# Weight subtractions in one place in the last scan round, 20 products moved, and 512-column gate and up products in the first feed-forward block

**Trace summary.** One profiled execution on the slowest core, in us unless ns is written; L12 is line 12 of the kernel. 1 busy time (PEld: TensorE's weight loads), 2 busy tenths in 40 slices (PEclk: granted clock), 3 DMA queues, 4 the chain that ended last, 5 costly groups with the idle time before them and its releaser, 6 DMA issues.

```text
span 1125.6 us, 33139 instructions; the slowest of 8 cores (1110.9 to 1125.6 us)
## 1 busy us (share of the span) xinstructions
PE 988.1 (88%) x14510; PEld 852.8 (76%) x14510; DVE 639.3 (57%) x999; ACT 548.5 (49%) x1044; POOL 267.8 (24%) x277
## 2 busy tenths in 40 slices
PE   3999999999578878878777778999999999799997
PEld 2857777877466666666666657899999989589997
DVE  2792114223266877878878563666556665546553
ACT  3233335332166766767667471454444453445553
POOL 0000110013225454445454322032223210200000
PEclk9999999999689999999999888999999999899999
DMA  8422343431212112021022322265555543357992
GB/s 248 147 77 94 150 151 149 150 121 57 66 40 78 46 37 70 12 78 51 32 79 55 110 66 99 82 205 180 187 188 178 180 157 97 129 188 256 330 326 81
DMA packets 45039, 141.41 MB, mean 126 GB/s; under 512 B 4768, under 2 KB 6944, under 8 KB 44896
## 3 DMA queue, kind: packets, MB, share of 16 engines
q1 hardware_dynamic: 39360, 119.29, 32.9%
q0 software_dynamic: 5392, 19.89, 4.5%
q10 hardware_dynamic: 144, 0.11, 0.0%
HBM read 121.97 MB, written 17.30 MB: 124 GB/s over the span
## 4 chain that ended last, share of the span: by engine, by line
PE 67%; issue 14%; DVE 6%; POOL 6%; ACT 5%; DMA 1%; DVEq 0%; POOLq 0%; ACTq 0%
PE ps L757 64%; POOL SP L725 3%; PE ps L918 2%; DMA h<-xT 1%; DVE Wc L1974 1%; POOL XT L719 1%; POOL Kc L715 1%; ACT XT L1557 1%; POOL T L694 1%; ACT XT L1554 1%; DVE y L2116 1%; DVE X L1970 1%; DVE T L2022 1%; DVE cwl L2071 1%; ACT T L1618 0%
## 5 line engine op out<-in xcount | busy, mean ns | idle before, releaser
L1657 ACT ACTIVATE cwh<-ring 128x1024 fp32r<-128x1024 f32 x108 | 112.3, 1055 | 101.6 <-PE ps L757 101.5
L757 PE MATMUL ps<-xhl,cwh 128*128 128x256 f32 x768 | 139.7, 284 | 1.9 <-DVE xhl L2134 1.9
L2071 DVE TENSOR_TENSOR cwl<-ring,cwh 128x1024 fp32r<-128x1024 f32 x86 | 103.7, 1223 | 56.5 <-ACT cwh L1657 53.7
L757 PEld LDWEIGHTS ps<-xhl,cwh 128*128 128x128 f32 x768 | 119.9, 192 | 2.7 <-issue 2.6
L757 PE MATMUL ps<-xhl,cwl 128*128 128x256 f32 x384 | 108.6, 283 | 0.0
L746 POOL TENSOR_TENSOR cwl<-ring,cwh 128x1024 fp32r<-128x1024 f32 x22 | 52.9, 2406 | 154.6 <-ACT cwh L1657 154.6
L725 POOL TENSOR_SCALAR SP<-S,pend 128x64 f32<-128x64 f32 x112 | 61.5, 549 | 116.0 <-DVE S L1987 98.4
L1835 DVE TENSOR_TENSOR wl<-wst,wh 128x1024 fp32r<-128x1024 f32 x16 | 21.8, 1359 | 117.8 <-ACT wh L1440 114.9
L757 PE MATMUL ps<-xh,wh 128*128 128x512 f32 x256 | 81.8, 401 | 0.0
L757 PE MATMUL ps<-xl,wh 128*128 128x512 f32 x256 | 79.4, 391 | 0.0
L757 PE MATMUL ps<-xh,wl 128*128 128x512 f32 x256 | 78.9, 389 | 0.0
(11 more groups left out here) (261 smaller groups left out, 2348.5 us busy)
## 6 DMA issues: line engine op xcount, KB each, us to landing
ring<-wt SPq DMA_DIRECT2D x134, 512.0 KB, 4.7
wst<-wt SPq DMA_DIRECT2D x26, 512.0 KB, 3.8
craw<-wt SPq DMA_DIRECT2D x26, 512.0 KB, 6.0
kv_scratch<-ost POOLq DMA_DIRECT2D x16, 512.0 KB, 3.1
wa_scratch<-ost POOLq DMA_DIRECT2D x16, 512.0 KB, 2.9
T<-wa_scratch SPq DMA_DIRECT2D x16, 256.0 KB, 5.0
vin<-kv_scratch SPq DMA_DIRECT2D x16, 256.0 KB, 3.5
T_b<-wa_scratch SPq DMA_DIRECT2D x16, 256.0 KB, 3.3
```

Of the source, the lines that this page charges most:

```text
L757: return pe.matmul(o, a, b, start=start, stop=stop, skip_group_check=True)
L1657: act.activation(c_hi_tile(n), loaded_tile(n), ACT.Copy).then_inc(cw_hi, 1)
L2071: dve.tensor_tensor(c_lo_tile(n), loaded_tile(n), c_hi_tile(n).bitcast(F32), ALU.subtract).then_inc(cw_lo, 1)
```

**Old kernel.**

| | before |
|---|---|
| median of 3 runs | 1131.44 us (1128.51 to 1204.33) |
| profiled execution, its own time | 1127.4 us |
| its span, slowest core | 1125.6 us (cores 1110.9 to 1125.6) |
| TensorE busy (PE) | 988.1 us, 88% |
| VectorE busy (DVE) | 639.3 us, 57% |
| ScalarE busy (ACT) | 548.5 us, 49% |
| GpSimd busy (POOL) | 267.8 us, 24% |
| chain that ended last | PE 67%, issue 14%, DVE 6%, POOL 6%, ACT 5% |
| first feed-forward block in that chain | TensorE without a break, 184.56 us from 727.30 |

**Computes.**

```python
def swiglu_ffn(x, w_gate_up, w_down):
    h = x @ w_gate_up
    gate, up = h[..., :D_FF], h[..., D_FF:]
    return (jax.nn.silu(gate) * up) @ w_down
...
for i in range(DEPTH):
    h = rmsnorm(x, norm_g[i, 0])
    h = rwkv7_time_mix(h, ...) if i % 2 == 0 else swa_sink_attention(h, ...)
    x = x + rmsnorm(h, norm_g[i, 1])
    h = swiglu_ffn(rmsnorm(x, norm_g[i, 2]), ffn_w_gate_up[i], ffn_w_down[i])
    x = x + rmsnorm(h, norm_g[i, 3])
```

**Patch.** A gate or up tile of the first feed-forward block now takes two products for each step: one of 512 columns, with the activations' hi and lo parts side by side, into a whole bank, and one of 256 columns. VectorE adds the bank's two halves with a `tensor_reduce` into `y`, once for gate and once for up in each round, and ScalarE's Silu and VectorE's product read the sums from there. In the last scan round the subtractions 4 to 7 are all done at `mW3` (before: at `mW3`, `X3`, `mW4` and `X4`), and 4 more products stand behind `PS6`, 8 behind `AS` and 8 behind `yt`.

```diff
--- before.py
+++ after.py
@@ -537,7 +537,7 @@
 
 
 
-        WO_BEHIND = {"BX": 6, "PS0": 6, "PS1": 6, "PS2": 6, "PS3": 6, "PS4": 6, "PS5": 6, "PS6": 4, "Y": 28}
+        WO_BEHIND = {"BX": 6, "PS0": 6, "PS1": 6, "PS2": 6, "PS3": 6, "PS4": 6, "PS5": 6, "PS6": 8, "AS": 8, "Y": 28, "yt": 8}
 
         EARLY = {n: n for n in range(WBUF)}
 
@@ -1188,6 +1188,11 @@
 
                 return mm(o, raw_tile(n)[:, kt * P:kt * P + P], b, first)
 
+            def both_parts(bank, n, kt):
+
+                mm(banks(bank), c_hi_tile(n)[:, kt * P:kt * P + P], xhl[:, kt, :, :].rearrange("p a b -> p (a b)"), kt == 0, False)
+                return mm(banks(bank)[:, 0:NA], c_lo_tile(n)[:, kt * P:kt * P + P], xhl[:, kt, 0, :], False, kt == KT - 1)
+
             def wait_weights(n):
                 if in_two[n]:
                     wait_split(pe, n)
@@ -1270,7 +1275,7 @@
                             for kt in range(KT):
                                 wait_n(i, kt)
                                 for up in range(2):
-                                    ins = three(banks(up)[:, 0:NA], n_c + up, kt, xhl[:, kt, 0, :], xhl[:, kt, 1, :], kt == 0, False)
+                                    ins = both_parts(up, n_c + up, kt)
                                     if kt == KT - 1:
                                         ins.then_inc(cw_used, 1)
                             n_c += 2
@@ -1280,7 +1285,7 @@
                             if f >= 2:
                                 pe.wait_ge(up_r, f - 1)
                             for kt in range(KT):
-                                ins = three(banks(bank)[:, 0:NA], n_c, kt, xhl[:, kt, 0, :], xhl[:, kt, 1, :], kt == 0, False)
+                                ins = both_parts(bank, n_c, kt)
                             ins.then_inc(cw_used, 1)
                             n_c += 1
                     if f >= 1:
@@ -1725,10 +1730,15 @@
                         n += 1
                         if L == 1 and f >= 1:
                             turned(f - 1)
-                        act.wait_ge(cw_used, n)
+                        if L == 0:
+                            act.wait_ge(rk_r, NHP + f + 1)
+                            gate = y[:, f % 2, :]
+                        else:
+                            act.wait_ge(cw_used, n)
+                            gate = banks(f % 2)[:, 0:w]
                         if f >= 2:
                             act.wait_ge(up_r, FT * L + f - 1)
-                        act.activation(sg[:, f % 2, 0:w], banks(f % 2 if L else 2 * f % 4)[:, 0:w], ACT.Silu).then_inc(sg_r, 1)
+                        act.activation(sg[:, f % 2, 0:w], gate, ACT.Silu).then_inc(sg_r, 1)
 
                         c_round(n + WBUF)
                         n += 1
@@ -2084,7 +2094,10 @@
                     step("zl", NR - 3)
                 if j < NR:
                     step(e, j)
-                elif e in WO_LO:
+                elif e == WO_LO[4]:
+                    for n in range(4, KT):
+                        c_lo(n)
+                elif e in WO_LO[:4]:
                     c_lo(WO_LO.index(e))
 
             def y_pair(i, m, bank, w):
@@ -2152,10 +2165,19 @@
                 w = NA if L == 0 else OWN
                 for f in range(FT + 1):
                     if f < FT:
+                        if L == 0:
+                            dve.wait_ge(cw_used, n + 1)
+                            if f >= 2:
+                                dve.wait_ge(sg_r, f - 1)
+                            dve.tensor_reduce(y[:, f % 2, :], banks(2 * f % 4).rearrange("p (h a) -> p a h", h=2), AX_X, ALU.add).then_inc(rk_r, 1)
                         c_lo(n + WBUF)
                         n += 1
                         dve.wait_ge(cw_used, n + 1)
-                        o = banks(f % 2)[:, OWN:NA] if L else banks((2 * f + 1) % 4)
+                        if L == 0:
+                            own.link(dve.tensor_reduce(y[:, 2 + f % 2, :], banks((2 * f + 1) % 4).rearrange("p (h a) -> p a h", h=2), AX_X, ALU.add))
+                            o = y[:, 2 + f % 2, :]
+                        else:
+                            o = banks(f % 2)[:, OWN:NA]
                         dve.wait_ge(sg_r, FT * L + f + 1)
                         dve.tensor_tensor(hid[:, f % 2, 0:w], sg[:, f % 2, 0:w], o[:, 0:w], ALU.mult).then_inc(up_r, 1)
                         c_lo(n + WBUF)
```

**After the run.** Run time went down by 0.58%.

| | before | after |
|---|---|---|
| median | 1127.13 us (11 runs, 1124.17 to 1204.33) | 1124.21 us (11 runs, 1117.85 to 1193.41) |
| ratio after / before | | 0.9942, 95% interval 0.9919 to 0.9965 |
| profiled execution, its own time | 1127.4 us | 1117.85 us |
| its span, slowest core | 1125.6 us | 1116.1 us |

The medians hold runs disturbed by a lower clock on a die (two of the 11 of before, five of the 11 of after), and the ratio is taken from the others. 0.58% of 1127 us is 6.5 us (3.9 to 9.1). The kernel is faster, by less than 2%.

The account below looks back on a forecast made before the run. TensorE was taken to bound the kernel in the first feed-forward block. From 1131.4 us, 4 us off for the block and 3 for the last scan round gave 1124.4 us, range 1118 to 1130.

Parts of the forecast that it names:

- The sum, 4 us in the block and 3 in the front: Whole kernel: 4 us saved in the first feed-forward block, about 3 us by the last scan round's moved subtractions and products.
- The change takes away one product and its load per step: Gate and up tiles of the first feed-forward block: 512 + 256 columns for 3 x 256, saving 3 to 5 us.
- its last term: Block step cost: 0.230 + 0.119 = 0.349 us for 3 x 0.119 = 0.357 us, over 352 steps.
- the timeline's rounding: Block step: with the rounding of the timeline's times, the saving was taken as 0.008 to 0.014 us a step.
- VectorE has room for 44 reductions: Block: reductions of 0.68 us add 1.4 us to a round of about 8.4 us, of which 5.2 are used; they fit.
- The strongest way to the other side: Block: reductions take 1.7 us each or are stretched, VectorE's round reaches 8.6 us, above TensorE's 8.4; kernel near 1136 us.
- The moved subtractions are worth a third to a half of 3.7 us: Last scan round: three 1.22 us subtractions move into VectorE's idle time before the state updates; a third to half on the chain.
- the 20 products 2.4, some of it given back: Last scan round: 20 products of 0.119 us fill TensorE's gaps, 2.4 us, partly given back where they delay a state update.

Follow-up runs that it names:

- the last two experiments: Whole change with products grouped in 8s by width: 1150.48 us, 0.9947 of the kernel before; whole change without the 44 reductions: block 185.3 and 185.0 us, cores 0 and 1.

**Why the prediction was right, and where it was wrong.**

The main cause of the outcome: the kernel became 0.58% faster, 6.5 us (interval 3.9 to 9.1), and the traces account for 6.2 of them. 3.7 us come from the last scan round and the output projection behind it: 2.4 are 20 products of 0.12 us taken out of the tail, 0.95 a stretch at half clock that is gone, and 0.3 a shorter chain of updates. 2.6 us come from the feed-forward block. With only the scan round changed the kernel took 0.9945 of before, with only the block changed 0.9976, and each part changed the length of its own stretch (46.9 to 43.2 us; 187.7 to 185.1 us, means of 8 cores).

- **The sum, 4 us in the block and 3 in the front (the last scan round and what follows up to the block), 7 in all.** Measured 6.5. The total was nearer than its terms: the block gave less and the front more. The predicted 1124.4 us is beside the median of 1124.21, but that is partly chance: the forecast stood on 1131.4 us for the kernel before, the median of three runs, whose median over 11 is 1127.13, and from there its 7 us would have given 1120.1. The difference was forecast well, and a part of that is luck too: 1 us in the front came from a clock that the forecast did not have, and it about made up for what the block fell short.
- **"The change takes away one product and its load per step", 3 to 5 us, say 4.** The mechanism was right, the size was off: 2.6 us. The step that failed is its last term, 0.230 + 0.119 us against 3 x 0.119. In the block a 512-column product is followed after 0.236 us, a 256-column one after 0.117, so a step takes 0.353 us, against 3 x 0.120 = 0.360: 7 ns over 352 steps is 2.5 us. The forecast took the 0.230 us from a stage where 512-column products follow one another. It took 0.119 from 336 products in 40 us, a count that holds three which only reach into the stretch: 333 start in it, 0.120 us each. These errors nearly cancelled, and its own difference, 8 ns a step or 2.8 us, was close; the 4 us came from widening it to 14 ns for the timeline's rounding. With the 512- and the 256-column products in groups of 8 the step took 349.5 ns and the block 183.9 us, 3.8 under before: most of the shortfall against 4 us goes with taking the two widths by turns at every product. That kernel ran on another chip, where two cores kept the full clock; without the reductions, the block took 185.0 and 185.3 us on those cores, as with the whole change on its own chip.
- **VectorE has room for 44 reductions.** This held. One took 0.69 us (0.68 was taken), VectorE went from 24.8 to 30.7 us busy of 40, and with the reductions left out the block took 185.0 to 185.3 us, as with them. The strongest way to the other side, reductions of 1.7 us or stretched beside GpSimd, did not happen. In the block VectorE's `hhl` subtraction of 256 columns took 2.25 us where it ran beside GpSimd's subtraction of 2.41 us, and 0.42 in the three rounds where it did not. The Trainium skill, "SBUF — State Buffer", section "Who interferes with whom", says that a VectorE `tensor_tensor` with both inputs in SBUF contends with GpSimd's reads, which those two numbers bear out, and that a `tensor_reduce` on trn2 never does. The trace agrees there too: on core 7 four of the 44 reductions ran at the same time as a GpSimd subtraction and took 0.68 to 0.69 us like the others. What did get stretched is the `hid` product. Before, it read a bank and took 0.42 us beside GpSimd's subtraction; now it reads `y`, so that both of its inputs lie in SBUF, and in the one round where it ran along with that subtraction from start to end it took 2.39 (VectorE and GpSimd, before on core 2, then after on core 7):

```profile
734.16 2.40 POOL L746 TENSOR_TENSOR cwl<-ring,cwh 128x1024 fp32r<-128x1024 f32 x1 [31.95 <-ACT cwh L1657]
735.88 0.42 DVE L2160 TENSOR_TENSOR hid<-sg,ps 128x256 f32<-128x256 f32 x1 [2.43 <-ACT sg L1731]
...
733.92 2.40 POOL L746 TENSOR_TENSOR cwl<-ring,cwh 128x1024 fp32r<-128x1024 f32 x1 [3.86 <-ACT cwh L1662]
734.21 2.39 DVE L2182 TENSOR_TENSOR hid<-sg,y 128x256 f32<-128x256 f32 x1
```

  It cost the block nothing that the traces show, since VectorE had room.
- **The moved subtractions are worth a third to a half of 3.7 us, the 20 products 2.4, some of it given back.** Right in its mechanism. With the subtractions moved alone, the way from the first update to the output step lost 1.25 us at full clock. The two edits do not add, as the forecast allowed: the 12 products put ahead of the output step cost 0.9 us there once the subtractions are gone. That leaves 2.7 us, which is what the two cores gained whose clock had never fallen, against 3 forecast. On top of the products, the move brought only 0.3 us.
- **What the forecast did not have: the clock.** Before, on six of eight cores TensorE ran at a granted clock of 0.50, 1.2 GHz, for 3.4 us around and behind the scan's output step, and its products stood 0.21 us apart. Just ahead it had waited for 0.47 us and 1.10 us. The kernel with only the block changed, whose front is that of before, showed it on seven cores. In the six kernels that had the moved products, the moved subtractions or both, none of the 8 cores did. The way from the output step to the block became 3.15 us shorter in the mean, of which the 20 products explain 2.4; the other 0.75 is the clock, and 0.2 more are its share just ahead of the output step. On the two cores that kept their clock the whole stretch from the first update to the block took 45.9 and 46.0 us before, on the six others 47.1 to 47.3. Without these 0.95 us the front would have given 2.7 and not 3.7. Why two cores kept their clock with the same waits is open.

The Trainium skill, "TensorE: Matmul & The Clock Gate", section "Back-to-back issue gap", gives N / 2.4 + 2.5 ns between the starts of isolated products at full clock, and says that where each has a weight load this counts too little at small N and too much at large N. By the formula one product fewer would be worth 2.5 ns a step, an estimate of 0.9 us over 352 steps. The fp32r products here, with a weight load each, stand further apart: 120 ns at 256 columns and 227 ns at 512, which is 13 to 14 ns over N / 2.4, so the formula counts too little at both, and 2.6 us were gained. The measurement decides.

**What to carry to other kernels.**

Where a product costs a fixed time beside its columns, merging two into one wide one saves that fixed time at most, so measure it as the distance of starts in the very sequence that will run: 7 ns a step came out where 8 to 14 were read elsewhere. Two edits that both work on the waits of one chain must be priced together: once the first has shortened a wait, what the second puts into it can lengthen the chain. Short waits of TensorE in a serial part can cost more than themselves: here a half-clock stretch came with them that cost 1.2 to 1.3 us on six of eight cores. Look at the granted clock right after such a part, core by core.

**What the hardware showed unexpectedly.**

- Both ways of shortening the idle time between the last update and the output step, 0.64 us of wait left or none, kept TensorE at 2.4 GHz on all 8 cores, where after waits of 0.47 and 1.10 us it fell to 1.2 GHz on six.
- A 512-column fp32r product is followed after 227 ns by another, after 236 ns by one of 256 columns; that one is followed after 117 ns, while 256 after 256 takes 120.
- A VectorE product of 256 columns beside GpSimd's subtraction took 0.42 us while one of its inputs came from PSUM, and 2.39 us when both came from SBUF.
- On the chip of the last two experiments, with the products grouped, cores 2 and 3 ran nearly the whole block at a granted clock of 0.81 (0.82 in the mean), and it took 205 to 206 us there instead of 184, with TensorE busy throughout. Stretch on core 2 in the grouped kernel:

```profile
780.00:820.00 40.00, 40.00 (x240) 37.15 (x239) 27.11 (x26) 16.71 (x21) 9.57 (x4) 0.81 0.54 165
```

  The Trainium skill, "TensorE: Matmul & The Clock Gate", section "Seeing it yourself", tells of a limit on peak current that takes the whole die to 13/16 of the clock, 0.81, once three of its cores run dense products. The 0.81 agrees; that cores 0 and 1 of the same die stayed at 1.00 does not fit a whole die, and in the traces before and after all 8 cores ran the block at 1.00.
